# Attention with values three to six key steps behind their scores, one pair of output banks and six banks for scores and projections

### Which function is being tuned?

```python
q = (rmsnorm(q_lat, q_norm_g) @ w_uq).reshape(B, S, MLA_HEADS, QK_NOPE + QK_ROPE)
kv = (rmsnorm(kv_lat, kv_norm_g) @ w_ukv).reshape(B, S, MLA_HEADS, QK_NOPE + V_HEAD)
...
s = jnp.einsum('bqhd,bkhd->bhqk', qb, k).astype(jnp.float32) * scale
s = jnp.where(causal[None, None], s, -1e30)
p = jax.nn.softmax(s, axis=-1).astype(v.dtype)
return jnp.einsum('bhqk,bkhd->bqhd', p, v)
```

### Which lines change?

The values of a step now follow when more than three steps are waiting, up to two steps' values per step. After a unit's last values the next two steps do no values, so up to six steps wait. There are six probability buffers in place of four, the two new ones in a tensor of their own. All units put their output into banks 0 and 1, and the rotation for scores, projections and transposes has banks 2 to 7 while attention runs.

```diff
--- before.py
+++ after.py
@@ -291,7 +291,8 @@
     targ = scr[:, 6144:8192].bitcast(F32)
     QnT = [scr[:, 0:1024], scr[:, 1024:2048]]
     Qr = [[oT[:, 14, :], oT[:, 15, :]], [scr[:, 2048:3072], scr[:, 3072:4096]]]
-    ptile = [scr[:, 8208 + 512 * k:8208 + 512 * (k + 1)] for k in range(4)]
+    ptx = sb("ptx", [128, 1024], BF16)
+    ptile = [scr[:, 8208 + 512 * k:8208 + 512 * (k + 1)] for k in range(4)] + [ptx[:, 0:512], ptx[:, 512:1024]]
     on = scr[:, 10256:10768].rearrange("p (s d) -> p s d", s=4)
     rt1 = scr[:, 10768:11792].bitcast(F32)
     qgT = xtr[:, 0:4096].rearrange("p (c t) -> p c t", c=4)
@@ -681,6 +682,7 @@
             one = KV[i][1][:, :, 128:129]
             P.op("pool", lambda e, one=one: e.memset(one, 1.0), writes=[one, Qr[0][0], Qr[0][1], Qr[1][0], Qr[1][1]])
         wcur = {}
+        rot["lo"], rot["cnt"] = 2, 6
 
         def weights(pr):
             if pr not in wcur:
@@ -740,14 +742,15 @@
             return work
 
         pend, late = [], []
-        ocnt = [0]
+        hold = [0]
+        po = [ps[0][:, :], ps[1][:, :]]
 
         def scores(h, t, kb, qa, k):
             hd = h % 2
             i = kb - qa
             c0 = 128 * i if i > 0 else 0
             qsl = slice(t * 512 + c0, (t + 1) * 512)
-            out, pt = gbank(), ptile[k % 4]
+            out, pt = gbank(), ptile[k % 6]
             ks = slice(kb * 128, (kb + 1) * 128)
             Kh, Qh, Rh = KV[hd][0][:, ks], QnT[hd][:, qsl], Qr[h // 2 % 2][hd][:, qsl]
             kp = kpe_dup[:, ks]
@@ -762,7 +765,7 @@
             act(pt[:, c0:512], out[:, c0:512], AF.Exp, scale=SCALE)
             return pt, max(i, 0)
 
-        def attend(h, t, kb, nkb, pt, s0, po):
+        def attend(h, t, kb, nkb, pt, s0):
             v = KV[h % 2][1][:, kb, :]
 
             def go(e):
@@ -789,6 +792,18 @@
             P.op("pe", go, reads=[on[:, :, :], ident[:, :]], writes=[out])
             copy(oT[:, h, t * 512:(t + 1) * 512], out)
 
+        def drain():
+
+            if hold[0] > 0:
+                hold[0] -= 1
+                return
+            for _ in range(2):
+                if len(pend) > 3 and hold[0] == 0:
+                    ent = pend.pop(0)
+                    attend(*ent)
+                    if ent[2] == ent[3] - 1:
+                        hold[0] = 2
+
         def step():
             for ent in late:
                 ent[0] -= 1
@@ -806,14 +821,11 @@
             for t in range(2):
                 qa = (T0 + 512 * t) // 128
                 nkb = qa + 4
-                po = [ps[2 * (ocnt[0] % 2)][:, :], ps[2 * (ocnt[0] % 2) + 1][:, :]]
-                ocnt[0] += 1
                 for kb in range(nkb):
                     pt, s0 = scores(h, t, kb, qa, k)
                     k += 1
-                    pend.append((h, t, kb, nkb, pt, s0, po))
-                    if len(pend) > 2:
-                        attend(*pend.pop(0))
+                    pend.append((h, t, kb, nkb, pt, s0))
+                    drain()
                     step()
                     done += 1
                     while nxt and len(nxt) > (steps - 2 - done) * total / steps:
@@ -827,6 +839,7 @@
             attend(*pend.pop(0))
         while late:
             late.pop(0)[1]()
+        rot["lo"], rot["cnt"] = 4, 4
 
     def sumsq(bank, c):
         act(bank, bank, AF.Square, accum_out=stat[:, c:c + 1])
```

### Where does the old version spend its time?

The page is one execution under the profiler, slowest core; times in us unless marked ns, Lnnn a source line. Parts: engine busy times, 40 slices in busy tenths (PEclk is TensorE's granted clock), DMA queues, the critical chain, the costliest instruction groups (busy, mean ns, idle before and its releaser), DMA issues.

```text
span 4864.6 us, 62719 instructions; the slowest of 8 cores (4847.9 to 4864.6 us)
## 1 busy us (share of the span) xinstructions
PE 4270.9 (88%) x23928; PEld 2076.4 (43%) x23928; DVE 1590.0 (33%) x2864; ACT 1470.4 (30%) x2679; POOL 204.9 (4%) x205
## 2 busy tenths in 40 slices
PE   0579898889979999999277999888899799999994
PEld 0334444544434444444133444555544344444442
DVE  0222005532155555400223203333212555555002
ACT  0341013420154444300044102555501444444000
POOL 1000000000000000000000000000000000000000
PEclk9889999999989999999688999999999999999997
DMA  9638872366964445354753442001245654543654
GB/s 154 138 53 111 104 118 46 62 96 104 128 171 77 80 70 87 58 82 74 190 121 49 73 74 48 16 14 25 62 70 83 168 83 70 82 75 62 82 74 150
DMA packets 330455, 423.77 MB, mean 87 GB/s; under 512 B 8496, under 2 KB 315696, under 8 KB 319408
## 3 DMA queue, kind: packets, MB, share of 16 engines
q0 software_dynamic: 312352, 328.22, 44.6%
q1 hardware_dynamic: 17808, 91.54, 5.6%
HBM read 714.37 MB, written 33.57 MB: 154 GB/s over the span
## 4 chain that ended last, share of the span: by engine, by line
PE 77%; DMA 9%; ACT 5%; DVE 5%; issue 3%; ACTq 0%; DVEq 0%; POOL 0%; SPq 0%; POOLq 0%
PE ps L338 57%; PE ps L948 12%; ACT sb_scr L345 4%; DMA wslot<-w_ada 3%; DMA sb_big<-out 2%; PE ps L770 2%; PE ps L756 2%; PE ps L757 2%; DMA wslot<-w_out 1%; DMA wslot<-w_ag 1%; DVE sb_scr L359 1%; DVE sb_big L359 1%; DMA sb_scr<-x 1%; PE ps L729 1%; DMA wslot<-w_in 1%
## 5 line engine op out<-in xcount | busy, mean ns | idle before, releaser
L345 ACT ACTIVATE sb_scr<-ps 128x512 bf16<-128x512 f32 (+2 forms) x1256 | 700.2, 565 | 2070.0 <-PE ps L338 1535.8
L338 PE MATMUL ps<-sb_big,wslot 128*128 128x512 bf16 x5632 | 1234.5, 382 | 17.7 <-DMA wslot<-w_ag 13.9
L338 PE MATMUL ps<-sb_mrg,wslot 128*128 128x512 bf16 x5632 | 1218.4, 380 | 0.0
L338 PEld LDWEIGHTS ps<-sb_big,wslot 128*128 128x128 bf16 x5632 | 553.3, 98 | 688.8 <-issue 37.5
L338 PEld LDWEIGHTS ps<-sb_mrg,wslot 128*128 128x128 bf16 x5632 | 551.7, 98 | 665.9 <-issue 3.3
L359 DVE SCALAR_TENSOR_TENSOR sb_scr<-sb_scr,sb_cols 128x512 f32<-128x512 f32 x704 | 528.8, 751 | 541.0 <-ACT sb_scr L345 504.3
L948 PE MATMUL ps<-wslot,sb_big 128*128 128x512 bf16 x2048 | 452.5, 379 | 0.0
L345 ACT ACTIVATE ps<-ps 128x512 f32<-128x512 f32 x128 | 74.5, 582 | 806.2 <-DVE sb_big L349 384.2
L948 PEld LDWEIGHTS ps<-wslot,sb_big 128*128 128x128 bf16 x2048 | 200.4, 98 | 241.6
L349 DVE TENSOR_TENSOR sb_mrg<-ps,sb_scr 128x512 bf16<-128x512 f32 (+1 forms) x96 | 66.4, 691 | 692.1 <-PE ps L338 416.9
L345 ACT ACTIVATE sb_scr<-ps,sb_cols 128x512 f32<-128x512 f32 x352 | 272.0, 773 | 0.0
(11 more groups left out here) (121 smaller groups left out, 3104.1 us busy)
## 6 DMA issues: line engine op xcount, KB each, us to landing
wslot<-w_up POOLq DMA_DIRECT2D x44, 2048.0 KB, 14.1
wslot<-w_ada POOLq DMA_DIRECT2D x24, 2048.0 KB, 27.7
wslot<-w_down POOLq DMA_DIRECT2D x32, 1408.0 KB, 10.8
sb_scr<-x SPq DMA_DIRECT2D x32, 1024.0 KB, 6.4
wslot<-w_in POOLq DMA_DIRECT2D x16, 2048.0 KB, 15.2
wslot<-w_ag POOLq DMA_DIRECT2D x16, 2048.0 KB, 14.6
wslot<-w_bg POOLq DMA_DIRECT2D x16, 2048.0 KB, 14.2
wslot<-w_out POOLq DMA_DIRECT2D x8, 2048.0 KB, 14.5
```

Of the source, the lines that this page charges most:

```text
L338: ins = e.matmul(out, lhsT=a, rhs=b, start=(k == 0), stop=(k == len(pairs) - 1))
L345: P.op("act", lambda e: e.activation(out=out, in_=in_, func=func, **kw), reads=[in_] + extra + list(reads), writes=[out] + acc + list(writes))
```

### How long did it take before?

| what | before |
|---|---|
| time, median of 3 runs | 4861.47 us (4860.3 to 4874.98) |
| the profiled execution: time, span of its slowest core | 4866.12 us, 4864.6 us |
| spans of the 8 cores | 4847.9 to 4864.6 us |
| TensorE (PE) busy | 4270.9 us, 88% of the span |
| VectorE (DVE) busy, ScalarE (ACT) busy | 1590.0 us, 1470.4 us |
| chain that ended last | PE 77%, DMA 9%, ACT 5%, DVE 5%, issue 3% |

### Did it help?

Run time went down by 1.3%.

The changed kernel took 4798.5 to 4805.6 us where the kernel before took 4860.3 to 4875.0 us: a ratio of 0.9871, with a 95% interval of 0.9841 to 0.99, about 63 us less. The profiled execution took 4803.76 us and its slowest core spanned 4802.2 us. (Executions in which a die ran at a lower granted clock are left out of every comparison here.) The rows of before came from core 3, so all that follows is read on core 3 of each kernel.

A forecast was written before the change was run, and what follows sets the result against it. It took TensorE, waiting for exponentials, to bound both attention stages; values -47, transposes +3, shared-piece reads +10 and banks -5 gave -39 us, so 4822 us, 8 times in 10 between 4793 and 4851.

The forecast's parts named there:

- main mechanism: Attention, 64-byte tracking: buffer 3 shares a piece with `on`, k with k+1; TensorE waits for exponentials, about 100 us within reach.
- Values that no longer wait: Value matmuls in attention: the added lag takes away nearly all 103 waits for exponentials, saving 47 us.
- about 10 units whose first values after the pause: First value step after the hold reads a buffer sharing a piece just written: about 1 us each, costing 10 us.
- Transposes: Transposes closing a unit gain nothing: 27 units lose about 1.4 us, 37 about 0.5 us; 56 us against 53 us.
- The six banks: Projections in attention: six banks free some 5 us of waits.
- The pause and the single output pair: Unit's end: the single output pair costs little; three score steps and projections nearly cover 1.9 us until the division ends.
- the strongest way to a slower kernel: Hold exposes the division every unit, some 90 us against 47 saved, kernel about 4900 us; slower overall given 0.07.

### Why the prediction held, and why its sum was too small

The main cause of the gain: in the kernel before, TensorE waited in attention for exponentials that it did not need, because neighbouring probability buffers, and the last of them and the divided output, share a 64-byte piece in the program's own bookkeeping of semaphores. (The divided output shares one with the scratch of the rotary step too, and the even heads' values with the first buffer.) With nothing changed but that bookkeeping (pieces of 32 bytes), the kernel took 0.9818 of the time before, and value matmuls waited 0.3 us for exponentials in place of 30.6 us. The change, at 0.9871 (about 63 us), steps over most of these false waits. It does so mainly by its buffers: six buffers in the kernel before, alone, shortened the attention stages by 43.8 us; values three steps behind on top of that made it 58.8 us; the full change made it 66.8 us.

The prediction was 4822 us, 39 us less, in a range of 4793 to 4851 us; the runs gave 4798.5 to 4805.6 us. Its main mechanism was right, its sum 24 us short. Term by term, with 0.16 us added to each recorded wait (the hidden part: a matmul of 512 columns is shown 0.38 us long, but in a chain the next one starts 0.22 us after it):

- Values that no longer wait: it said 47 us saved, less 10 us for about 10 units whose first values after the pause read a buffer that shares a piece with the newest exponential's. Measured: 30.6 us in 103 waits became 11.6 us in 13 waits, with the hidden part 47 to 14 us, so 33 us saved where the two terms gave 37. Ten of the 13 waits are the predicted ones, each of 0.9 us. Three are of a kind that the prediction did not have: the last values of an even head's unit waited for the exponential into the first buffer, with which the value rows share a piece. With the changed kernel's buffers begun 32 bytes later all 13 go.
- Transposes: the term said 53 us before and 56 us after, no gain. This was mis-sized. All waits before transposes sum to 48.0 us in 64 cases before and 40.0 us in 59 after, with the hidden part 58 and 49 us: 9 us saved. The term had 27 units that wait 1.4 us for the exponential into the buffer beside the divided output, and 37 that wait 0.5 us for the division. Waits for exponentials came 22 times at about 0.7 us, but by the regions that the kernel names only ten of them (6.8 us) were for that buffer; the other 12 were for a PSUM bank that ScalarE was still reading, and with the changed kernel's buffers begun 32 bytes later 16 waits for exponentials stay (5.8 us). Waits for VectorE came 37 times, as predicted, but 30 were for the division, at about 0.7 us, and seven, at about 2.1 us, for the rotary product that shares a piece with the divided output. That the counts agree is luck.
- The six banks: the term said 5 us from projections. Also mis-sized: waits of scores and projections for VectorE fell from 17.5 us in 27 cases to 7.6 us in 10, with the hidden part 22 to 9 us: 13 us.
- The clock: not in the sum. In the first attention block the granted clock was 0.98 before and 1.00 after (0.99 on core 5), worth about 0.02 x 247 = 5 us.
- The pause and the single output pair: it said that they cost little, and named as the strongest way to a slower kernel that they expose the division in every unit. No value matmul of the changed kernel waits for VectorE at all; what shows of the division are the 30 waits of transposes above (15.4 us), against 3 (3.7 us) before.

These come to 33 + 9 + 13 + 5 = 60 us of the 66.8 us that the attention stages lost on the core that was read. The rest may be waits too short to show: before, 191 weight loads of value matmuls came late but only 103 of the matmuls show a wait. That is argued, not shown. The hidden part and the worth of the clock are estimates too.

What was missed most was how much hangs on the banks once the order is changed. The changed kernel with four banks took 0.9956 of the time before, and 49.7 us of the gain in attention went. Of these 26 us are more recorded waits of scores and projections for VectorE, nearly all for banks that the rotary step holds, and about 20 us, an estimate, come from the granted clock, which averaged 0.92 in the first block. So the banks do not make the gain, as the kernel before shows, which with nothing but its buffers begun 32 bytes later and with its four banks had an attention 82.3 us shorter; but in this order of work they keep it.

### What carries over to other kernels?

Before giving a pipeline more depth, ask whether the wait is a true one: find out by the program's own tracking what the waiting instruction depends on. Buffers that follow one another must begin on the grain of that tracking, and so must whatever lies before the first and behind the last of them: here the even heads' values and the rotary scratch shared pieces as well, and the latter cost seven waits of 1.93 us. The Trainium skill says in "Perfetto Trace Analysis", section "Optimization Strategy", that a gap which keeps repeating can mean too little SBUF or PSUM for the next tile. Here it was not so: with finer tracking alone the same four buffers and four banks sufficed and value waits fell from 30.6 to 0.3 us. When the order of work changes, count again who holds each PSUM bank and for how long: with four banks and six buffers, going from two to three steps of lag brought 31.7 us in one block and cost 16.7 us in the other.

### What did the hardware show that was not expected?

TensorE's clock halved for several microseconds after short idle gaps that lie close together. In the changed kernel with four banks, TensorE had waited 1.37 us, done four transposes, and was waiting another 1.73 us when the granted clock fell from 1.00 to 0.50 (2.4 to 1.2 GHz); it was back at 1.00 some 7 us later, and this returned with nearly every second head of the first block. In the change with six banks, a single wait of 1.93 us before transposes at 843.46 us left the clock at 1.00. Four banks alone do not bring it about: in the kernel before with its buffers begun 32 bytes later the waits of scores and projections for VectorE summed to 29.0 us in 34 cases, none over 1.5 us, and the clock averaged 0.99 in the first block. The Trainium skill describes this in "TensorE: Matmul & The Clock Gate", section "A second HAM failure mode: psum-queue depth-cycling": small idles from cycling through PSUM banks make the clock go to and fro between its two levels. The trace agrees in part: the clock averaged 0.92 with four banks and 1.00 with six, and the wait in which it fell was for a bank; the wait of 1.37 us before it was for the rotary product beside the divided output.
